# Laying the samples' queries out during the prompt's attention, and weighing a batch's values after both halves of the next batch's scores

## The chip, the cores and the metric

The kernel runs on one core of one Trainium2 chip. The metric is the device time of the whole program in microseconds (us). The kernel before took 3035.03 us, the median of three runs (3034.7 to 3037.46).

## The reference, cut to what matters

One inference step of a two-layer decoder trunk, for a prompt of 1024 tokens and for a group of 8 sample sequences of 4 new tokens each, with shared weights. Layer 1 uses multi-head latent attention with 8 heads. For the samples it reads 4096 past positions out of a paged cache (latents of 256 numbers, rotary keys of 64):

```python
past_c = c_pool[page_table].reshape(B, -1, C_KV_LORA)      # B = 8, 4096 positions, 256
past_kr = kr_pool[page_table].reshape(B, -1, C_ROPE)       # 64
s_past = mla_scores(q_lat, q_rope, past_c, past_kr)        # q_lat (8, 4, 8 heads, 256)
s_new = mla_scores(q_lat, q_rope, cf, krf)                 # the 4 new tokens, causal
...                                                        # softmax over both, values = latents
```

The outputs are the same in both kernels, and everything is float32.

## The kernel before, in words

The kernel is a row of stages. Each is a block in which every engine has its own list of instructions, and the engines meet at its end. The two stages that the change touches follow one another.

**The prompt's attention** (`LatentAttention.__call__`, L2477). It walks over 4 pairs of heads times 8 blocks of 128 queries, 32 steps. Projections for the next pair of heads are filled in between; after step 23 there are none left. At the first step of each pair, `absorb` makes the samples' latent queries for it, `q_lat`, and VectorE copies their rotary part to `q_rope_sample` (L2866). SyncE has only weights to load here. At its end GpSimd fetches the first two rounds of pages early (`fetch_early`, L2930).

**The samples' attention** (`latent_samples`, L2937). It goes over 8 batches. A batch has 4 rounds; a round is 1024 of its 4096 positions: 1 MB of latents and 256 KB of rotary keys, fetched by GpSimd with two indirect DMAs (L2922 and L2928). Latents lie in a ring of 10 rounds, rotary keys in a ring of 3, the turned keys in a ring of 4. Rounds 4b and 4b+1 are the first half of batch b, 4b+2 and 4b+3 its second half. For each batch:

- VectorE turns the keys of a round in blocks of 32 x 32 (`turn_keys`, L3220 and L3223).
- TensorE computes the scores of a half (`score`, L3094): 160 small matmuls on 32 x 32 parts of the array, with the queries `ls_qT`, which must lie on all four quarters of the partitions. For that the queries are first put in another order (L3208, L3211, VectorE) and then copied four times by 8 and 16 DMAs from SyncE's queue (L3051, L3055), all at the start of this stage.
- VectorE takes the maximum of a half (`find_max`, L3230 to L3239), ScalarE the exponentials (`softmax`, L3173).
- TensorE turns the probabilities (`turn_probs`, L3115 and L3117), ScalarE copies them out, and TensorE multiplies them with the batch's latents (`weigh`, L3126 and L3129). The last of these signals `valued`.

The order on TensorE is written out by hand (L3132 to L3140): per batch `score_new(b)`, `score(b, 0)`, `turn_probs(b - 1)`, `weigh(b - 1)`, `score(b, 1)`. GpSimd may fetch round G only when the batch that lies in its slot has been weighed (L3076):

```python
if G >= RING:                                    # RING = 10
    wait(pool, valued, (G - RING) // QUARTERS + 1)
```

So weighing batch 0 releases rounds 10 to 13, batch 1 rounds 14 to 17, and so on; batch 5 releases 30 and 31. After batch 7 the eight partial results are merged (L3144 to L3161), and the output projection follows. SyncE loads w_uv after six batches are weighed and brings x back from its spill after the last score.

Of the kernel before, what the change touches and what calls it, by code (L numbers as in the profile page):

```python
# [26 lines left out]
P = 128  # L27
# [2388 lines left out]
class LatentAttention:  # L2416
# [60 lines left out]
    def __call__(self, stored, mix, cqT, cT, krT, q_lat, q_rope_s, pages):  # L2477
# [88 lines left out]
        with nc.Block() as block:  # L2566

            @block.sync
            def _(sp):
                self.table_loads(sp)  # L2570
                self.load(sp, 1)
                pages.load(sp)
                for i in range(PAIRS - 2):
                    wait(sp, projected, first_tile(i + 1))
                    wait(sp, turned, unit_number["uk", i, 1] + 1)
                    self.load(sp, i + 2)
                sp.wait_ge(stored, START + 64)
# [214 lines left out]
            def _(pool):  # L2792
# [16 lines left out]
                wait(pool, projected, PER_PAIR * PAIRS)  # L2809
                pages.fetch_early(pool)  # L2810

            @block.vector
            def _(dve):
# [32 lines left out]
                for step in range(STEPS + 2):  # L2846
# [35 lines left out]
class SamplePages:  # L2882
# [9 lines left out]
    def __init__(self, c, room):  # L2892
# [9 lines left out]
        self.rotary = c.at("rotary_sb", [P, self.ROTARY_RING, self.RUN, C_ROPE], F32, room + self.EARLY * self.RUN * C_KV * 4)  # L2902
        self.pool_c = d["cache_c_kv"][0].rearrange("n (r k) e -> (n r) (k e)", k=self.RUN)
# [9 lines left out]
    def find_rows(self, dve):  # L2913
        wait(dve, self.found_in, 16 * (self.SUBS + 1))
        for g in range(self.QUARTERS):
            self.c.nc.vector.tensor_scalar(self.rows[:, g, :], self.found[:], float(self.SUBS * self.QUARTERS), self.first[:, g:g + 1],
                                           ALU.mult, ALU.add).then_inc(self.rows_ready, 1)

# [18 lines left out]
def latent_samples(c, mix, q_lat, q_rope_s, c_new, krT, c_rows, room, project, w_out, pages):  # L2937
# [8 lines left out]
    LATENT_BLOCKS, ROTARY_BLOCKS = C_KV // Q, C_ROPE // Q  # L2946
# [8 lines left out]
    q_cleared = c.fresh("ls_q_cleared")  # L2955
    q_permuted = c.fresh("ls_q_permuted")
    q_placed = c.fresh("ls_q_placed")
# [16 lines left out]
    if True:  # L2974
        new_causal = c.at("new_causal_sb", [P, DEC_BATCH, SAMPLES], F32, room - 2048)
        same_query = c.at("same_query_sb", [P, P], F32, room - 1024)
        slot = RUN * C_KV * 4
        places = [95488, 95488 + slot, 33792, 33792 + slot] + [125824 + x * slot for x in range(4)]
        pages.latent += [c.at(f"pages_sb{s}", [P, RUN, C_KV], F32, places[s - pages.EARLY]) for s in range(pages.EARLY, RING)]
        latent, rotary = pages.latent, pages.rotary  # L2980
        turned_size = FEATURE_BLOCKS * RUN * Q
        spare_x = c.xT[:].rearrange("p k t -> p (k t)")
        keys_T = [spare_x[:, s * turned_size:(s + 1) * turned_size] for s in range(TURNED_RING - 1)]
        keys_T += [c.at("keys_T_sb", [P, turned_size], F32, 33792 + 2 * slot)[:]]
        keys_T = [t.rearrange("p (f k n) -> p f k n", f=FEATURE_BLOCKS, k=RUN) for t in keys_T]
        ends = [(TURNED_RING - 1) * turned_size]
        for size in (LC * DEC_BATCH * Q, DEC_BATCH * Q):
            ends.append(ends[-1] + size)
        assert ends[-1] <= KC * TOKENS
        ql = spare_x[:, ends[0]:ends[1]].rearrange("p (l b q) -> p l b q", l=LC, b=DEC_BATCH)  # L2990
        qr = spare_x[:, ends[1]:ends[2]].rearrange("p (b q) -> p b q", b=DEC_BATCH)
        probs = c.at("ls_probs", [P, KEYS + SAMPLES], F32, 60416)
        by_run = probs[:, 0:KEYS].rearrange("p (k i n) -> p k i n", k=RUN, i=QUARTERS)
        probs_T = c.at("ls_probs_T", [P, RUN + 1, P], F32, 95488 + 2 * slot)
        qT = c.at("ls_qT", [P, FEATURE_BLOCKS, DEC_BATCH, Q], F32, 125824 + 4 * slot)
        small = [64640]

        def sb(name, shape):
            at, small[0] = small[0], small[0] + -(-math.prod(shape[1:]) // 8) * 32
            assert small[0] <= 66560  # L3000
# [43 lines left out]
        with nc.Block() as block:  # L3044

            @block.sync
            def _(sp):
                wait(sp, q_permuted, 1)
                for i in range(QUARTERS):
                    for r in range(ROTARY_BLOCKS):  # L3050
                        sp.dma_start(qT[quarter(i), LATENT_BLOCKS + r], qr[quarter(r)]).then_inc(q_placed, 16)  # L3051
                wait(sp, q_permuted, 2)
                for i in range(QUARTERS):
                    for j in range(QUARTERS):
                        sp.dma_start(qT[quarter(i), 0:LATENT_BLOCKS].rearrange("p (l j) b q -> p l j (b q)", j=QUARTERS)[:, :, j],  # L3055
                                     ql[quarter(j)].rearrange("p l b q -> p l (b q)")).then_inc(q_placed, 16)
# [5 lines left out]
                wait(sp, scored, ROUNDS // 2)  # L3062
                sp.dma_start(c.xT[:], c.spill).then_inc(c.restored, 16)
# [4 lines left out]
            def _(pool):  # L3068
                nc.gpsimd.memset(qr[C_ROPE:2 * C_ROPE], 0.0).then_inc(q_cleared, 1)
                wait(pool, q_cleared, 1)  # L3070
                nc.gpsimd.memset(part[:, QUARTERS:QUARTERS + 1], MASKED).then_inc(q_cleared, 1)
                nc.gpsimd.memset(total[:, :, 2:3], 0.0).then_inc(q_cleared, 1)
                nc.gpsimd.memset(probs[:, KEYS:KEYS + SAMPLES], 0.0).then_inc(q_cleared, 1)
# [9 lines left out]
            def _(pe):  # L3083
                def score(b, half):
                    if b == 0 and half == 0:
                        wait(pe, q_placed, 16 * QUARTERS * (ROTARY_BLOCKS + QUARTERS))
# [12 lines left out]
                def score_new(b):  # L3099
                    if b == 0:  # L3100
                        wait(pe, q_permuted, 2)
                        wait(pe, q_cleared, 1)
# [63 lines left out]
            def _(act):  # L3166
# [26 lines left out]
                wait(act, q_cleared, 4)  # L3193
# [13 lines left out]
            def _(dve):  # L3207
                nc.vector.tensor_copy(qr[0:C_ROPE].rearrange("p b (h t) -> p h b t", h=C_HEADS),  # L3208
# [168 lines left out]
```

## Time and profile before

| | |
|---|---|
| median of the runs | 3035.03 us |
| the profiled execution's own time | 3030.73 us |
| its span, first to last instruction | 3028.8 us |
| TensorE busy | 2884.3 us, 95% |
| VectorE busy | 1556.7 us, 51% |
| ScalarE busy | 753.5 us, 25% |
| GpSimd busy | 302.5 us, 10% |
| granted TensorE clock, mean | 0.98 |

The profile names the engines PE (TensorE's matmuls), PEld (its weight loads), DVE (VectorE), ACT (ScalarE), POOL (GpSimd) and SP (SyncE); SPq is SyncE issuing DMAs. A row gives a line of the kernel, the operation, the tiles written and read, and in square brackets how long the engine was idle before it and what ended that idle time. A granted clock of 1.00 is 2.4 GHz, 0.50 is 1.2 GHz; a mean between lies over both. The DMA share is the mean busy share of the 16 DMA engines.

### The profile page before, as it was taken

To read this page: it belongs to the slowest core of one execution; us is meant where nothing else is said; L and a number is where in the kernel's file an instruction comes from. 1 tells how busy PE (TensorE), PEld (TensorE's weight loads), DVE (VectorE), ACT (ScalarE), POOL (GpSimd) and SP (SyncE) were. 2 spreads that over 40 slices of the span, in tenths; PEclk is the share of its full clock that TensorE was granted. 3 is DMA by queue.
4 is the path that set the end of the run, shared out by engine and by line. 5 is a ranking of instruction groups with operands and counts; after the bars stand their busy time and mean duration, and the time that the engine had idled before them with its cause. 6 is when DMAs were issued, how large, how long until landed. Compare 5 with 4: busy or idle time off the path is not lost. (4 is left out here: it accounts for less than half of the span.)

```text
span 3028.8 us, 51055 instructions
## 1 busy us (share of the span) xinstructions
PE 2884.3 (95%) x21226; PEld 2660.9 (88%) x21226; DVE 1556.7 (51%) x2993; ACT 753.5 (25%) x1305; POOL 302.5 (10%) x262
## 2 busy tenths in 40 slices
PE   8999999889999999999989999768899999999998
PEld 7888899779999999999986666545799999999998
DVE  3445444454655555555553444567346555555554
ACT  4444311343111111111233333212232111111113
POOL 3101132002000000000131000133010000000001
PEclk9999999999999999999989999989899999999999
DMA  6121111762898611110112000177321211111101
GB/s 197 50 71 50 36 51 36 266 256 60 291 305 289 206 44 42 52 45 28 42 69 77 16 1 4 68 251 272 106 63 43 60 51 42 46 51 42 42 28 68
DMA packets 204272, 288.88 MB, mean 95 GB/s; under 512 B 13114, under 2 KB 175956, under 8 KB 196500
## 3 DMA queue, kind: packets, MB, share of 16 engines
q1 hardware_dynamic: 195672, 177.78, 18.3%
q0 software_dynamic: 8448, 108.93, 10.0%
q8 instruction: 114, 1.87, 0.2%
q14 instruction: 38, 0.31, 0.0%
HBM read 263.95 MB, written 88.40 MB: 116 GB/s over the span
## 5 line engine op out<-in xcount | busy, mean ns | idle before, releaser
L906 PE MATMUL psum<-mlp_halves,w_up 128*128 128x352 f32 x6336 | 1012.3, 321 | 0.0
L906 PEld LDWEIGHTS psum<-mlp_halves,w_up 128*128 128x128 f32 x6336 | 1008.2, 188 | 0.8
L944 PE MATMUL psum<-acts,w_down 128*128 128x352 f32 x3168 | 514.7, 323 | 4.6 <-DVE xT L1115 3.2
L944 PEld LDWEIGHTS psum<-acts,w_down 128*128 128x128 f32 x3168 | 508.8, 188 | 6.1 <-DVE xT L1115 3.8
L1115 DVE TENSOR_TENSOR xT<-xT,psum 128x352 f32<-128x352 f32 x528 | 274.8, 521 | 239.5 <-PE psum L944 239.5
L1424 PE MATMUL psum<-h_ab,w_in_halves 128*128 128x352 f32 x2016 | 340.9, 326 | 4.3 <-PEq L280 3.3
L1424 PEld LDWEIGHTS psum<-h_ab,w_in_halves 128*128 128x128 f32 x2016 | 322.2, 189 | 18.1 <-issue 10.9
L988 ACT CAST acts<-window 128x1056 fp32r<-128x1056 f32 x44 | 47.4, 1077 | 705.8 <-PE psum L944 570.8
L606 PE MATMUL psum<-mlp_halves,project_w 128*128 128x352 f32 x1152 | 190.3, 328 | 8.3 <-DVE project_w L634 8.3
L606 PEld LDWEIGHTS psum<-mlp_halves,project_w 128*128 128x128 f32 x1152 | 189.0, 193 | 9.0 <-DVE project_w L634 8.6
L983 ACT ACTIVATE conv<-conv 128x1072 f32<-128x1072 f32 x44 | 48.4, 1101 | 534.8 <-DVE conv L1089 534.8
L1100 DVE TENSOR_TENSOR window<-psum,conv 128x352 f32<-128x352 f32 x132 | 63.8, 510 | 126.8 <-PE psum L906 125.3
L482 POOL TENSOR_TENSOR norm_temps<-norm_temps 128x352 f32<-128x352 f32 x54 | 59.4, 1117 | 693.2 <-ACT norm_temps L473 691.8
L3094 PE MATMUL psum<-xT,ls_qT 32*32 32x256 f32 x1920 | 79.5, 394 | 40.7 <-DMA ls_qT<-xT 28.3
L827 DVE TENSOR_TENSOR w_up<-mlp_raw,w_up 128x2048 fp32r<-128x2048 f32 x44 | 100.9, 2292 | 26.1 <-ACT w_up L820 25.5
L3094 PEld LDWEIGHTS psum<-xT,ls_qT 32*32 32x32 f32 x1920 | 50.3, 109 | 59.9 <-DMA ls_qT<-xT 28.4
L1723 POOL TENSOR_TENSOR w_in_halves<-w_in_raw,w_in_halves 128x1024 fp32r<-128x1024 f32 x27 | 64.2, 2378 | 310.7 <-ACT w_in_halves L1592 310.7
L1070 DVE TENSOR_TENSOR window<-psum,norm_scale 128x320 f32<-128x320 f32 x44 | 21.6, 492 | 136.2 <-PE psum L906 136.2
L2769 ACT ACTIVATE xT<-xT,mla_neg_max 128x128 f32<-128x128 f32 (+7 forms) x64 | 49.2, 769 | 149.7 <-DVE mla_neg_max L2857 149.7
L733 POOL TENSOR_TENSOR y_rows<-y_rows,final_g 128x1024 f32<-128x1024 f32 x5 | 11.8, 2380 | 746.6 <-ACT y_rows L725 746.6
L820 ACT CAST w_up<-mlp_raw 128x2048 fp32r<-128x2048 f32 x44 | 83.9, 1906 | 3.3 <-DMA mlp_raw<-in_w_up 3.1
L1093 DVE TENSOR_TENSOR conv<-conv,norm_scale 128x1024 f32<-128x1024 f32 x44 | 53.9, 1225 | 51.3 <-ACT conv L983 51.3
(335 smaller groups left out, 3437.6 us busy)
## 6 DMA issues: line engine op xcount, KB each, us to landing
mlp_raw<-in_w_up SPq DMA_DIRECT2D x88, 512.0 KB, 5.1
out_new_a_k_s<-in_cache_a_k POOLq DMA_DIRECT2D x8, 4088.0 KB, 15.3
out_new_a_v_s<-in_cache_a_v POOLq DMA_DIRECT2D x8, 4088.0 KB, 15.7
mlp_raw<-in_w_down SPq DMA_DIRECT2D x22, 1024.0 KB, 6.2
w_in_raw<-in_w_in_ab SPq DMA_DIRECT2D x28, 512.0 KB, 4.4
xT<-x_spill SPq DMA_DIRECT2D x2, 4224.0 KB, 14.6
ws_k_rows<-in_cache_a_k SPq DMA_DIRECT2D x8, 1024.0 KB, 9.3
ws_v_rows<-in_cache_a_v SPq DMA_DIRECT2D x8, 1024.0 KB, 9.0
```

Source lines behind the costliest of these rows:

```text
L482: self.c.nc.gpsimd.tensor_tensor(self.gather_to[:, n, :], self.gather_to[:, n, :], self.slot(o, n), ALU.add).then_inc(norm.gathered, 1)
L606: mm = nc.tensor.matmul(c.bank[self.bank_of(o, n)][:, 0:TILE], self.weights[o % 2][:, wx, k, :], self.halves[:, x, k, tokens_of(n)], start ...
L820: self.c.nc.scalar.copy(self.w_up[s][:, 0].rearrange("p a k n -> p (a k n)"), self.raw[:, 0:2, :].rearrange("p a n -> p (a n)")).then_inc( ...
L827: self.c.nc.vector.tensor_tensor(lo, self.raw[:, 0:2, :].rearrange("p a n -> p (a n)"), hi.bitcast(F32), ALU.subtract).then_inc(self.up_sp ...
L906: mm = nc.tensor.matmul(c.bank[TILES * part + n][:, 0:TILE], w_up[s][:, w, part, k, :], h[:, x, k, tokens_of(n)], start=k + w + x == 0, st ...
L944: mm = nc.tensor.matmul(c.bank[6 + t % 2][:, 0:TILE], w_down[:, w, s, o * P:(o + 1) * P], acts[s][:, x, tokens_of(n)], start=s + w + x == ...
L1093: nc.vector.tensor_tensor(conv[s][:, 0:SEQ], conv[s][:, 0:SEQ], scale[:, 0:SEQ], ALU.mult)
L1100: nc.vector.tensor_tensor(product(s)[:, n * TILE:n * TILE + m], c.bank[TILES + n][:, 0:m], conv[s][:, n * TILE:n * TILE + m], ALU.mult).th ...
L1115: nc.vector.tensor_tensor(x, x, c.bank[6 + t % 2][:, 0:TILE], ALU.add).then_inc(self.added, 1)
L1424: mm = nc.tensor.matmul(c.bank[tile_bank(t)][:, 0:TILE], halves[ch % 2][:, x, j, :], h[:, y, j, tokens_of(n)], start=j + x + y == 0, stop= ...
L1723: nc.gpsimd.tensor_tensor(halves[ch % 2][:, 1].rearrange("p k n -> p (k n)"), raw[:, ch % 2].rearrange("p k n -> p (k n)"), halves[ch % 2] ...
L3094: mm = nc.tensor.matmul(c.bank[i][quarter(G % QUARTERS), 0:2 * HALF], qT[quarter(i), f, b, :], keys_T[G % TURNED_RING][quarter(i), f].rear ...
```

## The change

Three things change.

1. The zeroing, the re-ordering and the 24 DMAs of the queries move out of the samples' stage into the prompt's attention, as methods of `SamplePages`. GpSimd zeroes before its early fetches, VectorE re-orders at step 25 (pair 3, block 1), SyncE copies behind its last weight load.
2. On TensorE `weigh(b - 1)` stands behind `score(b, 1)`; on ScalarE `take_out(b - 1)` stands behind `softmax(b, 1)`.
3. Places in the on-chip memory are dealt out anew so that the queries fit beside the prompt's tiles: the slots of the page ring (still 10), the turned keys (still 4), the probabilities and the small tiles. SyncE waits for `new_taken` too before it brings x back.

```diff
             @block.sync                       # the prompt's attention
                     self.load(sp, i + 2)
+                wait(sp, projected, PER_PAIR * PAIRS)
+                pages.place_queries(sp)
                 sp.wait_ge(stored, START + 64)
...
                 wait(pool, projected, PER_PAIR * PAIRS)
+                pages.clear_queries(pool)
+                wait(pool, pages.q_cleared, 1)
                 pages.fetch_early(pool)
...
+                    if b == 1 and i + 1 == PAIRS:
+                        wait(dve, projected, PER_PAIR * PAIRS)
+                        for x in range(2):
+                            wait(dve, copied[x], copied_by(x, unit_number["lat", i, 1]))
+                        pages.permute_queries(dve, q_lat, q_rope_s)
                     if 1 <= step <= STEPS:
                         copy_probs(dve, nc.vector.tensor_copy, 1, *divmod(step - 1, QB))
...
+    def clear_queries(self, pool):
+        self.c.nc.gpsimd.memset(self.qr[C_ROPE:2 * C_ROPE], 0.0).then_inc(self.q_cleared, 1)
+
+    def permute_queries(self, dve, q_lat, q_rope_s):
+        nc = self.c.nc
+        nc.vector.tensor_copy(self.qr[0:C_ROPE]..., q_rope_s[0:C_ROPE]...).then_inc(self.q_permuted, 1)
+        for j in range(C_KV // P):
+            cp = nc.vector.tensor_copy(self.ql[:, j]..., q_lat[:, j]...)
+        cp.then_inc(self.q_permuted, 1)
+
+    def place_queries(self, sp):
+        wait(sp, self.q_permuted, 1)
+        for i in range(self.QUARTERS):
+            for r in range(self.ROTARY_BLOCKS):
+                sp.dma_start(self.qT[quarter(i), self.LATENT_BLOCKS + r], self.qr[quarter(r)]).then_inc(self.q_placed, 16)
+        wait(sp, self.q_permuted, 2)
+        for i in range(self.QUARTERS):
+            for j in range(self.QUARTERS):
+                sp.dma_start(self.qT[quarter(i), ...], self.ql[quarter(j)]...).then_inc(self.q_placed, 16)
...
             @block.sync                       # the samples' attention
-                wait(sp, q_permuted, 1)
-                (the same 8 DMAs)
-                wait(sp, q_permuted, 2)
-                (the same 16 DMAs)
...
                 wait(sp, scored, ROUNDS // 2)
+                wait(sp, new_taken, DEC_BATCH)
                 sp.dma_start(c.xT[:], c.spill).then_inc(c.restored, 16)
...
                     score(b, 0)               # TensorE
                     if b >= 1:
                         turn_probs(b - 1)
+                    score(b, 1)
+                    if b >= 1:
                         weigh(b - 1)
-                    score(b, 1)
...
                     softmax(b, 0)             # ScalarE
+                    softmax(b, 1)
                     if b >= 1:
                         take_out(b - 1)
-                    softmax(b, 1)
...
-                nc.vector.tensor_copy(qr[0:C_ROPE]..., q_rope_s[0:C_ROPE]...).then_inc(q_permuted, 1)
-                for j in range(LC):
-                    cp = nc.vector.tensor_copy(ql[:, j]..., q_lat[:, j]...)
-                cp.then_inc(q_permuted, 1)
```

## Rows read from the trace of the kernel before

**Rows 1.** The page, part 1: busy time and share of the span.
```profile
PE 2884.3 (95%) x21226; PEld 2660.9 (88%) x21226; DVE 1556.7 (51%) x2993; ACT 753.5 (25%) x1305; POOL 302.5 (10%) x262
```

**Rows 2.** Waits, 1955 to 2170 us: who waited for whom, total, times, longest.
```profile
POOL pages_sb L2922 <- PE psum L3129: 41.8, 6, 9.4
...
PE psum L3094 <- issue: 9.2, 7, 2.3
```

**Rows 3.** Timeline at the stage's start: start, duration, instruction, idle before it.
```profile
1958.60 0.31 POOL L3069 MEMSET xT<- 64x256 f32 x1 [63.80 <-POOLq L2566]
...
1958.98 0.52 DVE L3211 COPY xT<-q_lat 128x256 f32<-128x256 f32 x2
...
1961.88 0.94 POOL L2922 DMA_INDIRECT pages_sb<-in_cache_c_kv,page_rows_sb  x1 [0.31 <-issue]
...
1964.21 10.38 SPq L3055 DMA_DIRECT2D ls_qT<-xT  x16
...
1969.62 2.31 DVE L3220 STREAM_TRANSPOSE keys_T_sb<-pages_sb 128x2048 f32<-128x2048 f32 x1 [1.14 <-DMA pages_sb<-in_cache_c_kv,page_rows_sb]
...
1971.86 0.67 DVE L3223 STREAM_TRANSPOSE keys_T_sb<-rotary_sb 128x512 f32<-128x512 f32 x1
...
1988.22 4.02 PE L3094 MATMUL psum<-xT,ls_qT 32*32 32x256 f32 x80 [28.29 <-DMA ls_qT<-xT]
```

**Rows 4.** Timeline of VectorE in step 25 of the prompt's attention.
```profile
1902.09 0.29 DVE L2727 COPY xT<-psum 128x128 f32<-128x128 f32 x1 [2.88 <-PE psum L2668]
```

**Rows 5.** Timeline of VectorE, first maximum and the turning of round 7.
```profile
1994.62 1.22 DVE L3230 TENSOR_REDUCE ls_part_max_sb<-psum 64x4 f32<-64x1024 f32 x1 [22.09 <-PE psum L3094]
...
2008.45 0.67 DVE L3223 STREAM_TRANSPOSE keys_T_sb<-rotary_sb 128x512 f32<-128x512 f32 x1
```

**Rows 6.** Timeline of GpSimd: first fetch after releases 1, 5, 6, second after 1.
```profile
2014.12 0.94 POOL L2922 DMA_INDIRECT pages_sb<-in_cache_c_kv,page_rows_sb  x1 [6.56 <-PE psum L3129]
...
2016.61 0.94 POOL L2922 DMA_INDIRECT pages_sb<-in_cache_c_kv,page_rows_sb  x1 [0.30 <-issue]
...
2084.71 0.94 POOL L2922 DMA_INDIRECT pages_sb<-in_cache_c_kv,page_rows_sb  x1 [7.83 <-PE psum L3129]
...
2100.68 0.94 POOL L2922 DMA_INDIRECT pages_sb<-in_cache_c_kv,page_rows_sb  x1 [6.02 <-PE psum L3129]
```

**Rows 7.** Timeline of VectorE: turning the two rounds after release 1; ends after 5, 6.
```profile
2019.92 2.31 DVE L3220 STREAM_TRANSPOSE xT<-pages_sb 128x2048 f32<-128x2048 f32 x1 [0.61 <-DMA pages_sb<-in_cache_c_kv,page_rows_sb]
...
2024.47 2.31 DVE L3220 STREAM_TRANSPOSE keys_T_sb<-pages_sb 128x2048 f32<-128x2048 f32 x1 [1.64 <-DMA pages_sb<-in_cache_c_kv,page_rows_sb]
2026.70 0.67 DVE L3223 STREAM_TRANSPOSE keys_T_sb<-rotary_sb 128x512 f32<-128x512 f32 x1
...
2097.20 0.67 DVE L3223 STREAM_TRANSPOSE keys_T_sb<-rotary_sb 128x512 f32<-128x512 f32 x1
...
2114.65 0.67 DVE L3223 STREAM_TRANSPOSE keys_T_sb<-rotary_sb 128x512 f32<-128x512 f32 x1
```

**Rows 8.** Two half scores by windows: PE, PEld busy, clock, DMA share, GB/s.
```profile
2002.09:2008.13 6.04, 6.04 (x160) 3.73 (x160) 0.74 0.94 342
2013.55:2017.78 4.23, 4.23 (x160) 2.86 (x144) 1.00 0.47 126
```

**Rows 9.** Timeline of TensorE: probabilities turned and one batch weighed.
```profile
2110.90 1.09 PE L3115 MATMUL psum<-ident_sb,ls_probs 128*128 128x128 f32 x8
...
2112.50 3.66 PE L3126 MATMUL psum<-pages_sb,ls_probs_T 128*32 128x256 f32 x64
...
2116.33 0.37 PE L3129 MATMUL psum<-c_rows,ls_probs_T 32*32 32x256 f32 x1
```

**Rows 10.** Windows: PE, PEld, DVE, ACT, POOL busy, clock, DMA share, GB/s.
```profile
2074.50:2076.50 2.00, 0.03 (x6) 0.02 (x4) 1.16 (x2) 0.00 (x0) 1.44 (x2) 1.00 1.05 416
2076.50:2080.40 3.90, 3.90 (x45) 2.45 (x49) 3.35 (x3) 0.97 (x2) 0.39 (x1) 0.56 1.00 411
```

**Rows 11.** Timeline of VectorE: first instruction of the merge, after the last values.
```profile
2130.81 0.28 DVE L3256 COPY ls_neg_T<-psum 8x128 f32<-8x128 f32 x1 [8.64 <-PE psum L3144]
```

More of the change, by code:

```diff
@@ L2945, in latent_samples @@
     Q = P // QUARTERS
-    LATENT_BLOCKS, ROTARY_BLOCKS = C_KV // Q, C_ROPE // Q
+    LATENT_BLOCKS, ROTARY_BLOCKS = pages.LATENT_BLOCKS, pages.ROTARY_BLOCKS
     FEATURE_BLOCKS = LATENT_BLOCKS + ROTARY_BLOCKS
@@ L2987, in latent_samples @@
[L2987 to L2992, printed above, removed]
+        at = (TURNED_RING - 1) * turned_size
+        assert at + DEC_BATCH * SAMPLES <= KC * TOKENS - DEC_BATCH * Q
@@ L2993, in latent_samples @@
+        new_causal = spare_x[:, at:at + DEC_BATCH * SAMPLES].rearrange("p (b n) -> p b n", b=DEC_BATCH)
+        same_query = c.at("same_query_sb", [P, P], F32, 115968)
+        ql, qr, qT = pages.ql, pages.qr, pages.qT
+        probs = c.at("ls_probs", [P, KEYS + SAMPLES], F32, 140672 + 3 * slot)
         by_run = probs[:, 0:KEYS].rearrange("p (k i n) -> p k i n", k=RUN, i=QUARTERS)
-        probs_T = c.at("ls_probs_T", [P, RUN + 1, P], F32, 95488 + 2 * slot)
-        qT = c.at("ls_qT", [P, FEATURE_BLOCKS, DEC_BATCH, Q], F32, 125824 + 4 * slot)
@@ L2996, in latent_samples @@
-        small = [64640]
+        probs_T = c.at("ls_probs_T", [P, RUN + 1, P], F32, 125824)
+        small = [95488 + slot + 4 * turned_size]
         def sb(name, shape):
             at, small[0] = small[0], small[0] + -(-math.prod(shape[1:]) // 8) * 32
-            assert small[0] <= 66560
+            assert small[0] <= 115968
             return c.at(name, shape, F32, at)
@@ L3068, in _ @@
             def _(pool):
[L3069 to L3073, printed above, removed]
+                nc.gpsimd.memset(part[:, QUARTERS:QUARTERS + 1], MASKED).then_inc(cleared, 1)
+                nc.gpsimd.memset(total[:, :, 2:3], 0.0).then_inc(cleared, 1)
+                nc.gpsimd.memset(probs[:, KEYS:KEYS + SAMPLES], 0.0).then_inc(cleared, 1)
                 for G in range(pages.EARLY, ROUNDS):
@@ L3085, in score @@
                     if b == 0 and half == 0:
-                        wait(pe, q_placed, 16 * QUARTERS * (ROTARY_BLOCKS + QUARTERS))
+                        wait(pe, pages.q_placed, 16 * QUARTERS * (ROTARY_BLOCKS + QUARTERS))
                     rounds = (QUARTERS * b + 2 * half, QUARTERS * b + 2 * half + 1)
@@ L3100, in score_new @@
                     if b == 0:
-                        wait(pe, q_permuted, 2)
-                        wait(pe, q_cleared, 1)
+                        wait(pe, pages.q_permuted, 2)
+                        wait(pe, pages.q_cleared, 1)
                     wait(pe, o_taken, max(0, b - 1))
@@ L3191, in take_out @@
                     nc.scalar.copy(o[:, b, :], out_of(b)[:, 0:C_KV]).then_inc(o_taken, 1)
-                wait(act, q_cleared, 4)
+                wait(act, cleared, 3)
                 for b in range(DEC_BATCH):
@@ L3243, in _ @@
                 wait(dve, small_in, 32)
-                wait(dve, q_cleared, 4)
+                wait(dve, cleared, 3)
                 for b in range(DEC_BATCH):
@@ L3265, in _ @@
                 wait(dve, merge, 4)
-                wait(dve, q_cleared, 5)
+                wait(dve, summed, 1)
                 nc.vector.tensor_tensor(share[:], weight[:], total_all[:], ALU.mult).then_inc(merge, 1)
```

42 lines of the change are left out of this document (21 added, 21 removed).

## The prediction

> **What bounds the kernel now.** I read the engines' busy line first: TensorE is busy 95% of the span [rows 1]. So a change in one stage moves the end by what it moves TensorE's next stage, and idle TensorE time in this stage is worth its full length. The stage is the sample group's latent attention, from 1958 us to the last weighted value at about 2130.5 us [rows 3, 11]. In its list of waits 9.2 us of TensorE in 7 gaps are put down to issue; longer than all of them together is one single wait, 28.29 us, for the DMAs that lay the queries out four times [rows 2, 3]. The list also shows GpSimd, which fetches the pages, waiting six times, 41.8 us, for a batch's values (L3129) [rows 2]. That second wait costs nothing today, but it is the release of the page ring, and the change moves it.
>
> Then I read the stage in order of time. At its start SyncE issues 24 small copies, the last 16 of them from 1964.21 to 1974.6, and the first scores start at 1988.22, although the keys of the first four rounds were turned by 1972.53 [rows 3]. After that a batch goes by every 17.3 us (GpSimd's first fetch after each release: 2014.12 for batch 0, 2100.68 for batch 5, so 86.56 / 5) [rows 6].
>
> **Part 1, queries placed early: removes the 28.3 us.** The copies, the permuting and the zeroing move to step 25 of the prompt's attention. VectorE's copies are about 1 us (the two of L3211 0.52 together [rows 3], the third, L3208, as small); after step 25's scores VectorE sits idle 2.88 us before its next probabilities [rows 4], so I cost them at nothing (1 us at most if they fell elsewhere). SyncE's 24 issues took about 15.5 us (16 of them 10.38 [rows 3]) and have some 55 us of a stage in which SyncE has nothing else to issue and the queue is almost empty; nobody waits for them until the next stage. GpSimd's memset and its wait stand before the early fetches, which nobody needs for 60 us.
>
> What is late next is the fetch of the pages. Round 3 was issued at 1961.88, landed for VectorE at 1969.62 and was turned at 1972.53 [rows 3]. Taking off 0.4 us for GpSimd's memset (0.31 [rows 3]) and its wait, which no longer stand before the fetches, VectorE is through with it at 1972.1. From there it does what it did from 1994.62 on (maximum of batch 0, rounds 4 and 5, maximum, rounds 6 and 7), which ended at 2009.12 and so took 14.5 us [rows 5]. The data just keeps up: rounds 2 to 7 are 6 x 1.31 MB, and at the 400 GB/s of a full queue (416 in [rows 10]) less some contention they are in by 1982. So round 7 is turned at 1986.6. Then one half of scores (4.23 us at full clock [rows 8]), the values of batch 0 (L3126 and L3129, 2112.50 to 2116.70, 4.2 us [rows 9]) and 0.3 us of signalling: the first release comes at 1995.4 instead of 2014.12. **Gain 18.7 us**, not 28.3.
>
> **Part 2, values behind both halves of the next scores: closes a loop.** The ring holds 10 rounds. Rounds 4b+6 and 4b+7 (the second half of batch b+1) may be fetched only when batch b-1 has been weighed. Before, TensorE had, between that release and the need for these rounds, the second half of batch b, the first of b+1, turning and weighing b: 4.2 + 4.5 + 1.6 + 4.2 = 14.5 us. Now the weighing of b-1 comes after score(b, 1), and that of b after score(b+1, 1). Between release and need stand only the first half of b+1 and a turning of probabilities: 4.5 + 1.6 = 6.1 us, and the next release cannot come before these rounds are scored.
>
> How long do they take? From GpSimd's first fetch to the second round turned: 2014.12 to 2027.37 = 13.25 us the first time, 2084.71 to 2097.87 = 13.16 the fifth, 2100.68 to 2115.32 = 14.64 the sixth, which shares the queue with w_uv (six in all; the first five mean 13.06) [rows 6, 7]. This is no free choice of the queue: while the four rounds of a release move, the DMA engines are full (share 1.05 at 416 GB/s) [rows 10]. So the loop is 13.06 + 0.1 + score 4.23 + values 4.2 + 0.28 signalling = 21.9 us, against 17.3 now.
>
> VectorE is not in it except for the two turns: in the new order it does two maxima and four rounds in 14.5 us of 22 [rows 5]. ScalarE takes the output behind the second softmax now; score_new of the next batch waits for that about 1 us, in TensorE's slack.
>
> **The clock.** TensorE will sit idle some 6 us in each period. After an idle stretch of 1.97 us at 2074.5 the granted clock was 0.56 over the next 3.9 us, that is mostly the lower level, 1.2 GHz [rows 10]; and the half score that started at 2002.09, after 3.2 us idle, took 6.04 us at a mean clock of 0.74 instead of 4.23 at 1.00 [rows 8]. That half score now stands in the loop, straight behind the idle. Ends: 0 (clock stays) and +1.8 us each; I take 1.8, since the idle is three times as long as those that did it. Period 23.7 us.
> The Trainium skill, "TensorE: Matmul & The Clock Gate", section "HAM oscillation — how this bites in real kernels", tells of a loop that waits for DMA 3 to 5 us per tile and starts every tile cold. By that rule all six score halves pay; were it not so here, the sum below would be 11 us lower. The two rows above agree with it for single gaps; no row of before shows the repeated pattern.
>
> Issue gaps: 9.2 us in 7 [rows 2], mostly in the first halves. Ends 0 and 1.3 us a period; I take 0.4, since about half of TensorE's work stands in the loop and the wait lets its instructions come in beforehand.
>
> **The tail.** Before: last first fetch 2100.68 to the end of values about 2130.5, 29.8 us [rows 6, 11]. After: 14.64 + 0.1 + 6.04 + 4.2 + turning 1.6 (1.09 and the waits between it and 2112.50 [rows 9]) + 4.2 = 30.8. +1.0. The merge that follows is as before; the restoring of x is issued after the last score, more than 10 us before the end, as now.
>
> **Sum**: -18.7 + 5 x (23.7 - 17.3) + 1.0 + 5 x 0.4 = -18.7 + 32.0 + 1.0 + 2.0 = **+16.3 us**. The profiled execution took 3030.73 us (span 3028.8), so it would be 3047; the runs' median lies 4.3 us above it at 3035.03, and the change adds to either: **3051.3 us**.
>
> **Rivals.**
> A. The clock stays at 2.4 GHz: 6 x 1.8 less, +5.5, 3040.5. For it: gaps of about 2 us did not all lower it. Against: 6 us is far longer. 0.14.
> B. Faster: the loop does not bind, because the rounds are there when TensorE asks. Then the period stays 17.3 and the start's 18.7 remain: 3016. It decides at a period of 17.3 + 18.7 / 5 = 21.0, less the tail's 0.2: the two rounds would have to be turned 10 to 11 us after the release while TensorE keeps its clock. Against it: 12.8 to 13.3 us five times, with full DMA engines. 0.10.
> C. The second round lands as fast as the first: 5.80 us after its issue (2014.12 to 2019.92) rather than 7.86 (2016.61 to 2024.47) [rows 6, 7]. 2.06 us less in five periods and the tail: +3.9, 3039. For it: nothing precedes the release on the queue. Against: nothing did at 2014.12 either. 0.05.
> The Trainium skill, "DMA: Bandwidth & Descriptors", section "Anatomy of one DMA — SWDGE (gpsimd) path", gives 2.0 us and bytes at 436 GB/s; for the 2.36 MB up to the second latents that is an estimate of 7.4 us from the first issue, where the trace has 10.35. By the page the sum would be about -1, so its rule is of case C's kind; the measured rows decide.
> D. Worse: an issue gap of up to 2 us falls into the loop each time, behind the low clock: 5 x 2 more, 3062 and above. 0.09.
> E. The change doesn't do what it says: the copies are held up behind the prompt's stage and the first scores start as late as now. The 18.7 fall away: 3070. Against: SyncE's earlier waits are long over by step 25. 0.02.
>
> **Chances.** The forecast itself (3043 to 3062) 0.60. A difference below 0.2% (6.1 us) is about what a measurement of this kernel can't tell from none. Slower by more: the forecast, D, E and a small part of A, 0.74 with rounding; within: most of A and C, 0.14; faster: B and a tail of C, 0.12. Range 3034 to 3064: it takes in A and C, the full clock cost and the issue gaps' bound, and leaves out B and the top of D and E.
>
> **What would show it.** In the profile after: TensorE no longer waits for ls_qT; the first scores start near 1964, GpSimd's first release near 1995. Then GpSimd's first fetches 22 to 25 us apart; TensorE's waits before a batch's second half on VectorE's turned keys (L3223), about 6 us each, six times, with low clock behind each; VectorE waiting for pages, as before, 13 us after each release. The last values near 2145 to 2148. If the fetches stand 17 us apart, the loop is wrong; if they stand 22 apart, the clock term; if the first release is later than 2000, the start.

## The result and the profile after

The kernel after took 3050.12 us (median of five runs, 3046.92 to 3055.96), beside 3035.03 for the kernel before on the same chip. The ratio is 1.0054 with a 95% interval of 1.0039 to 1.0069, that is 12 to 21 us slower. The forecast was 3051.3. The profiled execution took 3046.92 us with a span of 3044.9, against 3028.8 before: +16.1 us.

The page's busy line stands beside [rows 1]. TensorE's busy time is 9.0 us longer, although it computes the same; the rest of the 16.1 us is idle time.

```profile
PE 2893.3 (95%) x21226; PEld 2663.6 (87%) x21226; DVE 1557.1 (51%) x2993; ACT 753.3 (25%) x1305; POOL 301.9 (10%) x262
```

The waits from 1955 to 2185 us answer to [rows 2]. Each row is who waited for whom, the total in us, how often, the longest.

```profile
POOL pages_sb L2966 <- PE psum L3158: 78.2, 6, 13.8
DVE xT L3243 <- DMA pages_sb<-in_cache_c_kv,page_rows_sb: 51.3, 7, 10.7
PE psum L3123 <- DVE keys_T_sb L3246: 39.8, 8, 8.1
PE psum L3123 <- DVE xT L3246: 7.4, 2, 5.3
```

The single wait for `ls_qT` is gone, and so are the seven gaps put down to issue. In their place the scores (now L3123) wait for VectorE's turned keys (L3246; six of the eight waits, 36.6 us, lie behind the first release), VectorE waits for the pages, and GpSimd waits for the values (L3158), 78.2 us instead of 41.8. Three engines wait for each other in a ring: that is the loop.

The start of the stage, by time, beside [rows 3]: start, duration, instruction, and in brackets the idle time before it and what ended it.

```profile
1899.40 5.08 SPq L2956 DMA_DIRECT2D ls_qT<-xT  x8
1904.52 10.27 SPq L2960 DMA_DIRECT2D ls_qT<-ls_ql  x16
...
1964.40 0.68 PE L3123 MATMUL psum<-xT,ls_qT 32*32 32x256 f32 x8 [5.35 <-DVE xT L3246]
...
1970.42 2.31 DVE L3243 STREAM_TRANSPOSE keys_T_sb<-pages_sb 128x2048 f32<-128x2048 f32 x1 [2.34 <-DMA pages_sb<-in_cache_c_kv,page_rows_sb]
...
1987.03 0.67 DVE L3246 STREAM_TRANSPOSE keys_T_sb<-rotary_sb 128x512 f32<-128x512 f32 x1
...
1996.81 0.93 POOL L2966 DMA_INDIRECT pages_sb<-in_cache_c_kv,page_rows_sb  x1 [10.68 <-PE psum L3158]
```

The copies are issued by 1915 (a copy lands 2.0 us after its issue, by the median), the first scores start at 1964.40, and the first release comes at 1996.81, 17.3 us earlier than in [rows 6].

One turn of the loop follows, by time: GpSimd's fetches of the second release, VectorE turning the two rounds, TensorE's second half, the values, the next release.

```profile
2020.40 0.94 POOL L2966 DMA_INDIRECT pages_sb<-in_cache_c_kv,page_rows_sb  x1 [13.75 <-PE psum L3158]
...
2027.20 2.31 DVE L3243 STREAM_TRANSPOSE xT<-pages_sb 128x2048 f32<-128x2048 f32 x1 [8.60 <-DMA pages_sb<-in_cache_c_kv,page_rows_sb]
...
2030.34 2.31 DVE L3243 STREAM_TRANSPOSE keys_T_sb<-pages_sb 128x2048 f32<-128x2048 f32 x1 [0.23 <-DMA pages_sb<-in_cache_c_kv,page_rows_sb]
2032.57 0.67 DVE L3246 STREAM_TRANSPOSE keys_T_sb<-rotary_sb 128x512 f32<-128x512 f32 x1
...
2033.39 0.60 PE L3123 MATMUL psum<-xT,ls_qT 32*32 32x256 f32 x1 [6.35 <-DVE keys_T_sb L3246]
...
2039.59 3.66 PE L3155 MATMUL psum<-pages_sb,ls_probs_T 128*32 128x256 f32 x64
2043.18 0.61 PE L3158 MATMUL psum<-c_rows,ls_probs_T 32*32 32x256 f32 x2
...
2044.06 0.94 POOL L2966 DMA_INDIRECT pages_sb<-in_cache_c_kv,page_rows_sb  x1 [12.74 <-PE psum L3158]
```

Every step starts as the one before it ends, from one release to the next: 12.84 us until the rounds are turned (2033.24), 6.35 for the half score, 4.2 for the values, 0.27 of signalling, 23.66 in all. The loop runs over three batches: the weighing of batch 1 frees the slots for the second half of batch 3, and behind the scores of that half stands the weighing of batch 2, which gives the next release.

The clock, by windows: PE, PEld, DVE, ACT, POOL busy, then granted clock, DMA share, GB/s. The first is TensorE's wait, the second the half score behind it, the third the values. The fourth has the 160 products of the half score before the wait alone (PE and PEld).

```profile
2026.98:2033.28 6.30, 0.06 (x1) 0.00 (x0) 5.82 (x5) 0.35 (x2) 2.49 (x3) 0.75 1.00 402
2033.28:2039.70 6.42, 6.31 (x164) 3.90 (x168) 6.35 (x7) 1.74 (x6) 0.00 (x0) 0.71 0.40 164
2039.70:2044.00 4.30, 4.09 (x66) 1.99 (x64) 2.28 (x4) 1.61 (x5) 0.00 (x0) 1.00 0.00 0
...
2020.89:2025.44 4.55, 4.54 (x160) 3.08 (x160) 1.00 0.70 235
```

TensorE does nothing, the granted clock falls from 2.4 to 1.2 GHz during the wait (mean 0.75), and the half score starts low: its own 160 products take 6.27 us (the 6.31 of the window has four records of the values in it), where the half before the wait took 4.55 at 1.00. [rows 8] have 4.23 for a half at 1.00, but their window starts at 2013.55 and the first products of that half at 2013.23, so it misses the first 0.3 us. By the values the clock is back at 2.4 GHz. The DMA engines are full while TensorE waits (1.00 at 402 GB/s) and empty while it weighs (0.00).

The later releases and the end:

```profile
2068.03 0.94 POOL L2966 DMA_INDIRECT pages_sb<-in_cache_c_kv,page_rows_sb  x1 [13.58 <-PE psum L3158]
...
2091.93 0.93 POOL L2966 DMA_INDIRECT pages_sb<-in_cache_c_kv,page_rows_sb  x1 [13.72 <-PE psum L3158]
...
2115.67 0.94 POOL L2966 DMA_INDIRECT pages_sb<-in_cache_c_kv,page_rows_sb  x1 [13.73 <-PE psum L3158]
...
2147.78 0.28 DVE L3279 COPY ls_neg_T<-psum 8x128 f32<-8x128 f32 x1 [8.58 <-PE psum L3174]
```

From 1996.81 to 2115.67 are five periods of 23.77 us, where [rows 6] give 17.31. The merge starts at 2147.78, 16.97 us later than in [rows 11]: -17.3 (start) + 32.3 (five periods) + 2.0 (tail, 32.1 us instead of 30.1).

### The profile page after: what moved, and what is told of

Read it like the earlier page. It is cut to its first block and busy times, and to the rows that moved or that the text cites. A ratio compares the mean times of both kernels' runs of the same rounds, so it can differ in the third digit from the quotient of the medians.

```text
span 3044.9 us, 51059 instructions
## 1 busy us (share of the span) xinstructions
PE 2893.3 (95%) x21226; PEld 2663.6 (87%) x21226; DVE 1557.1 (51%) x2993; ACT 753.3 (25%) x1305; POOL 301.9 (10%) x262
## 5 line engine op out<-in xcount | busy, mean ns | idle before, releaser
L3123 PE MATMUL psum<-xT,ls_qT 32*32 32x256 f32 x1920 | 89.0, 423 | 47.2 <-DVE keys_T_sb L3246 39.8
L3123 PEld LDWEIGHTS psum<-xT,ls_qT 32*32 32x32 f32 x1920 | 55.9, 117 | 73.4 <-issue 59.2
L733 POOL TENSOR_TENSOR y_rows<-y_rows,final_g 128x1024 f32<-128x1024 f32 x5 | 11.8, 2382 | 746.6 <-ACT y_rows L725 746.6
L3243 DVE STREAM_TRANSPOSE xT<-pages_sb 128x2048 f32<-128x2048 f32 x24 | 55.1, 2297 | 55.9 <-DMA pages_sb<-in_cache_c_kv,page_rows_sb 51.3
```

The lines of the kernel that those rows point to most:

```text
L3123: mm = nc.tensor.matmul(c.bank[i][quarter(G % QUARTERS), 0:2 * HALF], qT[quarter(i), f, b, :], keys_T[G % TURNED_RING][quarter(i), f].rear ...
L3243: nc.vector.transpose(to[:, 0:LATENT_BLOCKS].rearrange("p f k n -> p k f n"), latent[s][:].rearrange("p k (f n) -> p k f n", n=Q)).then_in ...
```

## The experiments

Times are medians; the ratio is to the kernel before, run on the same chip. "First scores" is the start of TensorE's first scores in this stage, "merge at" the start of the instruction of [rows 11]; both are from one profiled execution.

| kernel | us | ratio [95%] | first scores | first release | mean period | merge at |
|---|---|---|---|---|---|---|
| before | 3035.03 | | 1988.22 | 2014.12 | 17.31 | 2130.81 |
| after | 3050.12 | 1.0054 [1.0039, 1.0069] | 1964.40 | 1996.81 | 23.77 | 2147.78 |
| early placing alone | 3012.57 | 0.9917 [0.9903, 0.9932] | 1965.80 | 1992.93 | 18.05 | 2113.15 |
| new order alone | 3070.32 | 1.0115 [1.0098, 1.0132] | 1986.45 | 2017.85 | 23.90 | 2169.49 |
| after, 22 or 42 fillers | 3057.21 | 1.0066 [1.0050, 1.0081] | 1970.31 | 2002.53 | 25.08 | 2159.00 |
| after, 22 fillers | 3039.74 | 1.0020 [1.0011, 1.0030] | 1963.38 | 1995.74 | 22.18 | 2136.23 |
| after, values split | 3018.95 | 0.9951 [0.9934, 0.9967] | 1964.35 | 1991.17 | 18.77 | 2120.36 |
| early placing, fetches paced | 3015.23 | 0.9933 [0.9919, 0.9946] | 1968.59 | 1997.38 | 17.59 | 2119.62 |
| after, release delayed | 3061.97 | 1.0092 [1.0076, 1.0107] | 1963.79 | 1996.38 | 26.29 | 2160.04 |
| early placing, release delayed | 3013.39 | 0.9927 [0.9912, 0.9943] | 1968.36 | 1995.25 | 17.42 | 2118.48 |
| early placing, ring of 8 | 3060.21 | 1.0091 [1.0074, 1.0108] | 1968.13 | 1995.13 | 25.25 | 2160.00 |

The nine kernels that place the queries early start this stage's scores between 1963.38 and 1970.31 in their profiled executions, though no edit touches what stands before. From there to the first release it is 32.2 to 32.6 us in the new order with whole values and 26.8 to 28.8 in the others. So a difference of a few us between two merge times can come from the start alone, and is corrected for it below where that matters.

### The two halves of the change, each alone

Early placing alone (the old order on TensorE and ScalarE in the kernel after):

```diff
-                    score(b, 1)
                     if b >= 1:
                         weigh(b - 1)
+                    score(b, 1)
...
-                    softmax(b, 1)
                     if b >= 1:
                         take_out(b - 1)
+                    softmax(b, 1)
```

> The changed kernel with the values put back ahead of the second half of the scores, on TensorE and ScalarE: part 1 and the new places alone. Loop theory: TensorE no longer waits 28.3 us, the first release comes near 1991.5 (2014.12 before), then releases stay 17.3 us apart, as in the kernel before, and the tail is 29.8 us: about 23 us below the kernel before, 3012 us. Rival (the slower batches come from the new places or from the queries' copies, not from the order): releases stay 23 to 24 us apart and the time is 3045 or more.

New order alone (the reverse of this edit in the kernel before):

> The kernel before with only the order changed: values behind both halves of the next scores, queries still placed at the stage's start. Loop theory: the first release comes 4.2 us later (2018.3), the five periods are 23.8 instead of 17.3, the tail 2 us longer: +38 us, 3073. Rival (order innocent): 3035 within 4 us.

Waits of early placing alone, and its first and last release:

```profile
POOL pages_sb L2966 <- PE psum L3158: 46.2, 6, 10.4
...
PE psum L3123 <- issue: 11.8, 8, 2.5
```
```profile
1992.93 0.94 POOL L2966 DMA_INDIRECT pages_sb<-in_cache_c_kv,page_rows_sb  x1 [6.91 <-PE psum L3158]
...
2083.19 0.94 POOL L2966 DMA_INDIRECT pages_sb<-in_cache_c_kv,page_rows_sb  x1 [6.21 <-PE psum L3158]
```

Waits of the new order alone:

```profile
POOL pages_sb L2922 <- PE psum L3129: 80.6, 6, 14.4
...
PE psum L3094 <- DVE keys_T_sb L3224: 40.6, 6, 8.2
PE psum L3094 <- DMA ls_qT<-xT: 28.4, 1, 28.4
```

Of these two halves, the waits of TensorE for the keys of a batch's second half (`keys_T_sb`, L3246, here L3224) come with the order: none with early placing alone, six in the new order alone, with the 28.4 us wait still in front of them. By the merge's start, early placing brings 17.7 us with the old order and 21.7 with the new one; the order costs 38.7 and 34.6. By the medians of the runs (3037.53 for the kernel before on the chip of these two), early placing brings 25.0 and 17.7, and the order costs 32.8 and 40.1 (with the change's +15.1 from its own chip). So the change is a gain of 18 to 25 us with a loss of 33 to 40 in it, and the better half alone beats both kernels: 0.9917 of before, and 0.9864 of after (0.9917 / 1.0054, from two chips' ratios). The order on TensorE and that on ScalarE were always changed together, so ScalarE's share in the loss isn't tested alone; in the loop shown above nothing waits for it. The new places of the tiles are in early placing alone and cost nothing that shows.

The expectations held in the main. Two numbers missed: with early placing alone the periods are 18.05 us and not 17.3 (more on this under the issue gaps), and the new order alone cost 32.8 us in the medians where 38 were expected, although its stage is 38.7 us longer.

### Is the low clock part of the price?

To keep TensorE busy in its wait, matrix products of constants into a bank that the next turning of probabilities overwrites (22 in batch 2, 42 in later batches):

```diff
                         turn_probs(b - 1)
+                        wait(pe, copied, P_UNITS * b - 1)
+                        for _ in range({1: 0, 2: 22}.get(b, 42)):
+                            nc.tensor.matmul(bank_of(P_UNITS * b)[:, 0:P], c.ident[:], c.ones[:], start=True, stop=True)
                     score(b, 1)
```

> The changed kernel with 22 (batch 2) or 42 (batches 3 to 7) filler matmuls of 128 x 128 behind the turning of probabilities, into a free bank, so that TensorE is busy for about 5 of its 6.3 us of waiting. They compute nothing that is used. Clock theory: the second half of the scores runs at 2.4 GHz, 4.25 us instead of 6.0 to 7.2, periods 21.9 instead of 23.8, six times about 2 us: 3038 to 3040. Rival (the clock is not on the path, the loop is all of it): 3050 or slightly more. Second rival: the fillers outlast the wait and cost as much as they give: 3050 to 3055 with the clock at 1.00.

It brought nothing: 1.0066 against the change's 1.0054, with intervals that overlap, and periods that are 1.3 us longer (25.08). Windows of this kernel, the fillers with columns as above, and then the half score's 160 products alone:

```profile
2033.07:2042.72 9.65, 9.65 (x92) 9.53 (x100) 8.89 (x10) 1.82 (x7) 1.11 (x2) 1.00 0.74 288
...
2042.64:2047.19 4.55, 4.54 (x160) 3.08 (x160) 1.00 0.01 4
```

The clock did stay at 2.4 GHz and the half score took 4.55 us. But 42 fillers lasted 9.6 us, longer than the wait that they were to fill: each float32 product stands twice in the trace, so it takes 0.23 us, where I had counted one record. The second rival named for this run held in kind (its 3050 to 3055 was a little low), and the run says nothing on the price. In batch 2, with 22 fillers, the period was 22.26 us. So the same again with 22 everywhere:

```diff
-                        for _ in range({1: 0, 2: 22}.get(b, 42)):
+                        for _ in range(22 if b >= 2 else 0):
```

> As the run with 22 and 42 fillers, with 22 in every batch from 2 on: 22 took 5.2 us there (42 took 9.6 and outlasted the wait), so some 1.3 us of each wait are left. Clock theory: granted clock 1.00 through all second halves, 4.5 us each, periods 22.2 (the one of batch 2 was 22.26 in the run before) instead of 23.8, the tail 2 to 3 us shorter: 10 us below the changed kernel, 1.001 to 1.003 times the kernel before. Rival (the clock is not on the path): 1.005.

Timeline of TensorE in this kernel: fillers, what is left of the wait, the half score's first product; then two of GpSimd's releases.

```profile
2046.98 5.18 PE L3168 MATMUL psum<-ones_sb,ident_sb 128*128 128x128 f32 x44 [0.20 <-ACT ls_probs_T L3218]
...
2053.33 0.37 PE L3123 MATMUL psum<-xT,ls_qT 32*32 32x256 f32 x1 [1.17 <-DVE keys_T_sb L3249]
```
```profile
2039.94 0.93 POOL L2966 DMA_INDIRECT pages_sb<-in_cache_c_kv,page_rows_sb  x1 [12.65 <-PE psum L3158]
...
2062.29 0.93 POOL L2966 DMA_INDIRECT pages_sb<-in_cache_c_kv,page_rows_sb  x1 [12.45 <-PE psum L3158]
```

132 idle products in the stage's path (six times 22, and nothing taken away) made the kernel about 10 us faster than after: 1.0020 against 1.0054, and the merge 11.5 us earlier, 1.0 of it from an earlier start. All six half scores behind the fillers took 4.55 us at a clock of 1.00. The period fell to 22.18 us. So of the 6.5 us that a period grew, the clock is at least 1.6, and at most 4.9 are the order alone. At least, because in two of the five periods the rounds were turned before the fillers ended: at 2029.26, 11.65 us after their release, while the fillers ran to 2031.06. The half scores themselves, a mean of 6.40 us in the five periods of the kernel after against 4.55, put the clock at 1.9.

### Is it the release that comes too late?

If so, releasing two of the four rounds before the scores must open the loop again. The values are weighed in two parts, rounds 0 and 1 before `score(b, 1)`, rounds 2 and 3 behind it:

```diff
                     if b >= 1:
                         turn_probs(b - 1)
+                        weigh(b - 1, 0)          # rounds 0, 1; signals freed
                     score(b, 1)
                     if b >= 1:
-                        weigh(b - 1)
+                        weigh(b - 1, 1)          # rounds 2, 3; signals valued
...
-                        wait(pool, valued, (G - RING) // QUARTERS + 1)
+                        wait(pool, freed if (G - RING) % QUARTERS < 2 else valued, (G - RING) // QUARTERS + 1)
```

> The changed kernel with the values of a batch in two parts: rounds 0 and 1 of batch b-1 before score(b, 1), rounds 2 and 3 behind it. The first part signals by itself, and GpSimd fetches rounds 4b+6 and 4b+7, whose slots it frees, on that signal. Loop theory: the release of the next second half no longer stands behind score(b, 1), the periods fall to TensorE's work: 17.3 if the two parts together take the 4.2 us of one, 20 to 21 if each takes as long as the whole did. 3018 to 3034. Rival (not the release but the position of the values on TensorE costs the time): periods stay at 23.8 or rise, 3050 to 3070.

Waits of this kernel, and both parts of one batch's values:

```profile
POOL pages_sb L2966 <- PE psum L3166: 39.0, 6, 6.9
...
PE psum L3124 <- issue: 1.6, 2, 0.9
...
PE psum L3124 <- DVE keys_T_sb L3255: 0.9, 1, 0.9
```
```profile
2005.27 3.65 PE L3160 MATMUL psum<-pages_sb,ls_probs_T 128*32 128x256 f32 x32
2008.85 0.40 PE L3166 MATMUL psum<-c_rows,ls_probs_T 32*32 32x256 f32 x1
...
2013.33 3.65 PE L3160 MATMUL psum<-pages_sb,ls_probs_T 128*32 128x256 f32 x32
```

TensorE's waits for turned keys fell from 39.8 us to 0.9 with the same order of scores, and the kernel takes 1% less than the change (0.9951 against 1.0054). The mean period is 18.77 us, between the 17.3 and the 20 to 21 that were expected. Half of the values takes as long as all of them (3.65 us for 32 records, 3.66 for 64), so this kernel does 3.65 us more per batch. It lost only 6.4 us in all to early placing alone, since it was spared other losses of that kernel: its first halves behind the first release took 4.54 to 5.08 us, those of early placing alone 6.15 to 8.39.

### Does each microsecond of the loop count?

Ten small GpSimd memsets behind each release, 1.93 us and 0.3 of signalling, so d = 2.2 us, once in the kernel after and once in early placing alone:

```diff
+                        if (G - RING) % QUARTERS == 0:
+                            for n in range(10):
+                                nc.gpsimd.memset(c.mark[:, 0:64], 0.0).then_inc(delayed, 1)
+                                wait(pool, delayed, 10 * ((G - RING) // QUARTERS) + n + 1)
```

> The changed kernel; behind each of the six releases GpSimd does 10 small memsets one after the other, which take d us, before it fetches. Loop theory: every one of the six loops grows by the whole of d, the time by 6 d (d is about 2 to 3 us, so +12 to +18). Rival (TensorE's or VectorE's own work sets the periods): less than half of 6 d, since TensorE has 6 us of slack in each.

> The same delay d in the early-only kernel (old order). Loop theory: the release stands two batches from its need there, so most of d is hidden: the time grows by 0 to 2 d in all (in the kernel before the keys were turned 0.8 to 6 us ahead of their use). Rival (the fetch is on the path in either order): +6 d as in the changed kernel.

The memsets of the kernel after with the delay, first and last of six, and the wait that grew:

```profile
1996.38 1.93 POOL L3109 MEMSET mark<- 1x64 f32 x10 [10.46 <-PE psum L3163]
...
2127.82 1.93 POOL L3109 MEMSET mark<- 1x64 f32 x10 [12.22 <-PE psum L3163]
```
```profile
PE psum L3128 <- DVE keys_T_sb L3251: 51.9, 8, 8.8
```

In the new order the merge moved by 12.3 us (12.9 from the first scores), nearly six times d (13.2), the ratio by 0.0038 or 11.5 us, and TensorE's wait for turned keys from 39.8 to 51.9. In the old order the same delay cost 3 us by the ratios (0.9927 against 0.9917, intervals that overlap). By the merge's start it is 5.3, but 2.6 of them stood there at the first scores, before the first delay; 2.8 are left. Most of the delay lay under TensorE's work, though not all: behind the first release TensorE waited 5.9 us for turned keys where it had waited 0.5. A release has slack in the old order and none in the new one.

### Is it the order, or the distance that the ring leaves?

Early placing with the old order, but a ring of 8 rounds, in which a release is again needed one half score later. The two slots fall away, and the load of w_uv waits for one more batch (not shown in the cut):

```diff
-    RING, ROTARY_RING, EARLY = 10, 3, 2
+    RING, ROTARY_RING, EARLY = 8, 3, 2
```

> Early queries and the old order, with a page ring of 8 rounds instead of 10 (w_uv waits for one batch more, since its slot is used longer). Loop theory: now all rounds of batch b+2 wait for the release of batch b, and the first half of batch b+2 is scored before batch b+1 is weighed, so the same kind of loop of one batch stands in the old order: 13.1 us to two turned rounds + 4.3 to 6.0 of scores + 1.6 turning + 4.2 values + 0.3 = 23.5 to 25.3 us a period instead of 18.0 in early-only: 3040 to 3050, 1.002 to 1.005 of the kernel before. Rival (only the place of the values in the order matters, not how far a release stands from its need): as early-only, 0.992.

Waits, two releases, and a first half score of this kernel:

```profile
PE psum L3123 <- DVE xT L3245: 59.0, 7, 9.7
```
```profile
2021.34 0.94 POOL L2966 DMA_INDIRECT pages_sb<-in_cache_c_kv,page_rows_sb  x1 [16.43 <-PE psum L3158]
...
2046.06 0.93 POOL L2966 DMA_INDIRECT pages_sb<-in_cache_c_kv,page_rows_sb  x1 [14.27 <-PE psum L3158]
```
```profile
2033.89 6.15 PE L3123 MATMUL psum<-xT,ls_qT 32*32 32x256 f32 x160 [8.58 <-DVE xT L3245]
```

The old order with two rounds less has the same illness: TensorE waits 8.58 us, now before the first half (`xT` instead of `keys_T_sb`), the clock is low behind it (6.15 us for the half at a mean of 0.73), and the periods are 25.25 us. So what decides is how much TensorE work lies between a release and the need for its rounds, not the order as such. The direction and the period were as expected (the top of 23.5 to 25.3), the time of 3060 above the expected 3040 to 3050: five periods of 7.2 us more are 36, and the tail, 38.6 us instead of 30.0, I had left out.

A ring of 12 in the new order would be the other side of this test. It wasn't tried: the places dealt out in this kernel are for ten slots, and whether two more would fit was not worked out.

### The issue gaps

Early placing alone has 11.8 us of TensorE's waits put down to issue, the kernel after has none. My guess was contention with the fetches of rounds 3 and 4 of a release, so GpSimd holds these until the first latents are turned:

```diff
+                        if (G - RING) % QUARTERS == 2:
+                            wait(pool, keys_turned, 2 * (G - 2) + 1)
```

> Early queries, old order, and GpSimd holds back the third and fourth round of each release until VectorE has turned the latents of the first. Queue theory (TensorE's issue gaps in the first halves, 1.6, 1.6, 1.7, 2.5 and 1.0 us in the early-only run, come from the page copies that fill the DMA engines for 13 us on end; they were gone where the values were split): gaps fall below 1 us a batch and the time is 5 to 8 us below early-only, about 3005 or 0.989 of the kernel before. Rival (the gaps have nothing to do with it): as early-only, 0.992, or worse where VectorE waits for the held-back rounds, up to 1.000.

```profile
PE psum L3125 <- DVE xT L3247: 9.6, 5, 5.3
PE psum L3125 <- issue: 8.4, 9, 1.6
```

The gaps stayed (8.4 us in 9), and the kernel was no faster (0.9933 against 0.9917, intervals that overlap). The guess isn't supported, and the cause of these gaps stays open.

They are not cheap. A first half of early placing alone, its 160 products alone (PE, PEld, clock, DMA share, GB/s):

```profile
2014.37:2022.76 8.39, 6.80 (x160) 3.47 (x160) 0.80 1.02 401
```

It has a gap of 1.58 us in it and a mean clock of 0.80, and takes 8.39 us instead of 4.55. The six first halves behind the first release took 7.1 us in the mean, where the kernel before has 6.5: that is most of the 0.7 us by which these periods are longer than its 17.3.

## Why the prediction was right, point by point

**What bounds.** Right. What TensorE loses in this stage is lost nearly whole at the end: the merge moved by 16.97 us and the span by 16.1.

**Part 1, forecast -18.7.** The wait is gone as said, its edits cost nothing (VectorE's copy after step 25, at 1902.09 in [rows 4], stands at 1902.01), and the late next thing was the pages' fetch. Measured -17.3. Round 3's latents came for VectorE at 1970.42, 0.8 us later than before instead of 0.4 earlier; it was turned at 1973.32 and round 7 at 1987.70, 1.2 and 1.1 us later than worked out. The other 0.3 us is the half score, 4.55 us and not 4.23. Why the round landed later was not settled; in early placing alone, whose code is the same up to there, the same fetch took 6.6 us from its issue to VectorE's use where it took 8.7 here (7.7 before), so this varies between executions by more than the miss.

**Part 2, the loop without the clock, forecast 21.9.** Right, and this is what the experiments back most: 22.18 us with the clock held. Its half score term was 0.3 us low (4.55 us, not 4.23). The two rounds were turned 12.99, 12.84, 12.26, 13.14 and 12.84 us after their releases (mean 12.81, forecast 13.06) and 14.61 the sixth time (14.64). Two runs show the mechanism from outside: opening the ring earlier removes the waits, and shortening it brings them into the old order.

**The clock, forecast +1.8 each.** Right in kind. The low half of 6.04 us was read rightly, and 4.23 + 1.8 is just that; but against a base of 4.55 the clock's part of it is 1.5. These are windows of the first, second and last half score behind such a wait in the kernel after: length, PE busy (with four records of the values), clock, DMA share, GB/s.

```profile
2009.94:2016.00 6.06, 6.06 (x164) 0.74 0.38 151
2033.39:2039.70 6.31, 6.31 (x164) 0.72 0.38 153
...
2130.43:2137.70 7.27, 7.27 (x164) 0.62 0.01 2
```

By their own 160 products the six took 6.05, 6.27, 7.16, 6.20, 6.34 and 7.23 us, so 1.5 to 2.7 above 4.55, and the five that lie in periods 0.4 us more in the mean than the 6.04 of the forecast. Two of them had a lower mean clock than the rest (0.69 and 0.62 against 0.71 to 0.74), and the last is part of the tail's extra us. The repeated pattern, which no row of before showed, is now seen six times in six. By the section of the Trainium skill, "TensorE: Matmul & The Clock Gate", "HAM oscillation — how this bites in real kernels", every tile behind such a DMA wait starts cold; the trace agrees for the half scores (mean clock 0.62 to 0.74), and in the run with 22 fillers, where TensorE was busy for 5.2 us of each wait, all six ran at 1.00.

**Issue gaps, forecast +2.0.** The one step that failed: there were none in the loop. The reason I gave for a low value, that the wait lets the instructions come in beforehand, fits this but no run tests it. What I took too low for the clock and the start made up for it.

**The tail, forecast +1.0.** Measured +2.0; the last half score alone is 1.2 above its forecast (7.23 instead of 6.04).

**The sum.** Forecast -18.7 + 32.0 + 1.0 + 2.0 = +16.3. Measured -17.3 + 32.3 + 2.0 = +17.0 at the merge, +16.1 in the span, +15.1 between the medians. The merge itself took 0.9 us longer than before (its last copy starts at 2166.27, before at 2148.39), so the stages behind it gave 1.8 back, which wasn't traced. The errors are +1.4, +0.3, +1.0 and -2.0: part of the closeness is that they cancel. They cancel within the period too: forecast 13.06 us to turned rounds and 6.14 to the end of the half score, measured 12.81 and 6.49. And the stage's start alone varies by several us between executions, so a hit to 1.2 us in 3050 is luck; the forecast's worth is in the direction, the loop and its period.

**The rivals.** A, the clock stays: refuted by the windows. The run with fillers, which makes it true, took 3039.74 us where A said 3040.5; this closeness too has errors in it that cancel, since the half score was longer than A's sum has it and some rounds came faster (11.65 us). B, the loop does not bind: refuted by 36.6 us of waits behind the first release, and by the delay that costs nearly its full length. But its limit was worked out wrongly: from a period of 20.8 us, 4.23 + 4.2 + 0.28 + 0.1 leave 12.0 us for the two rounds with the clock kept, and 10.2 with it low, not 10 to 11. With 12.26 to 13.14 us measured in the kernel after, and 11.65 once with fillers, B was nearer than the prediction made it. C, the second round lands fast: its latents were there for VectorE 7.59 us after their own issue the first time (1999.30 to 2006.89), against 7.86 before and 5.80 for C. By the Trainium skill, "DMA: Bandwidth & Descriptors", section "Anatomy of one DMA — SWDGE (gpsimd) path", an estimate of 7.4 us from the first issue; measured 10.08, so trace and page differ and the measurement decides. D, issue gaps in the loop: none. E, copies held up: the last was issued 49 us before the first scores.

## What to carry to other kernels

Before moving the operation that frees a buffer, write down the loop from release to the next release: fetch until usable, the work that needs it, the freeing operation. If its sum is above the present period, the move closes the loop, and the engine that idles in it may pay again in clock. When a change has a part with a gain and a part with a loss, price them apart and try each alone: here the gain was hidden in a slower kernel.

## What the runs showed of the hardware that I had not expected

- Half of the values took as long as all of them. The products of four rounds go to four groups of 32 columns of the array: 64 records took 3.66 us, and 32 records to two of the groups 3.65 us. Splitting this work over time doubled it.
- Useless work made the kernel faster: 22 constant products, 5.2 us, in each of six waits (3.4 to 8.1 us without them) saved 1.6 us a period.
- A float32 product of 128 x 128 by 128 x 128 stands as two records; 22 of them, back to back, are 44 records in 5.18 us.
- Low clock behind like waits doesn't cost the same each time: a wait of 5.8 us was followed by a half score of 7.16 us and one of 6.7 us by 6.20. A wait of 1.9 us before `score_new` was followed by a half score at 0.73 in the kernel after and by one at 1.00 in the kernel after with the release delayed.
- The idle gaps that the trace puts down to issue (up to 2.8 us inside a half score) make up 11.8 us in early placing alone. Behind the first release there are none in the kernels in which TensorE waits some 6 us for turned keys in every batch, but none either with the values split, where it waits 0.5 us for ScalarE in every batch and not for keys. The length of the wait alone doesn't explain them.
